# Value rows of two token tiles in the order in which the dense dot products become ready, in a streaming encoder step on one core

## The chip, the cores and the metric

One core of one Trainium2 chip runs the whole kernel. The metric is the time of one execution on the device, in microseconds (us); lower is better. A profile of one execution gives the instructions of each engine: PE (TensorE), PEld (its weight loads), DVE (VectorE), ACT (ScalarE), POOL (GpSimd), SP (SyncE); a name with q behind it is the sequencer of that engine.

## The reference, cut to what matters

A trunk layer runs for a prompt of 512 tokens and for a sample of 32 tokens. All that the change touches is the last part, a product-key expert layer:

```
expert = take(cidx, sel)                # per token and head: 16 of 16384 experts, 8 heads
gate   = softmax(sc)                    # their 16 weights
a      = einsum('td,thkd->thk', hx, u_tab[expert])     # a dot product with a row of u for each
w      = gate * gelu(a)
out    = einsum('thk,thkd->td', w, v_tab[expert])      # a weighted sum of rows of v
```

Each token thus has 128 (head, rank) slots, each with an expert number, a gate, a dot product with a row of `peer_u` (2048 floats) and a row of `peer_v` (2048 floats) to add. The sum over the slots of one token may be taken in any order.

## The kernel before, in words

Tokens are worked on in tiles of 128: tiles 0 and 1 (group 0), tiles 2 and 3 and the 32 sample tokens `QT` (group 1). After attention and routing the expert layer is done in two ways.

**Shallow (tiles 0, 1 and the sample).** POOL gathers one row of `peer_u` or `peer_v` for each of the 128 tokens by an indirect DMA (1 MB) into one of four slots (`first`, `GR = 4`). DVE waits for the slot (`arrived`), then takes a dot product (`dot_product`, L1537) or adds the weighted row to an accumulator in SBUF (`add_row`, L1545 and L1547), and frees the slot. POOL issues row n only when row n - 4 has been consumed (`gather_row`, L1700). The list `ORDER` fixes the order; it has 578 entries before `TAIL`. DVE takes them in the generator `shallow`, and `rest` runs small steps after given entries: `finish_var(0, 0)` after entry 441, and `finish_var(1, 1)` after entry `TAIL - 8`.

**Dense (tiles 2 and 3).** The dot products of all 16384 experts with the 256 tokens are computed on PE: SP streams 128 blocks of 1 MB of transposed `peer_u` through `ring` (4 buffers), `dense(t0, t1)` runs 16 matmuls for each block into two PSUM buffers, four blocks a trip, 32 trips. ACT copies each 128x256 result to `stage` and stores it to `dots_dram` (`dense_out`, L1125). Between the trips ACT does other work in a fixed order: `finish(0, 0)` after trip 13, for instance, which squares the finished tile 0 and lets `finish_var(0, 0)` on DVE go on; `finish(1, 1)` comes after all 32 trips.

**The tail.** When all blocks are stored, POOL gathers the selected dot products, 128 numbers for each slot column (`gather_dot`, L1707), and the rows of `peer_v`, one of each in turn. For each batch of 8 slots ACT copies the dot products to `wts` and takes their gelu (`dots_in`), DVE multiplies by the gates (L1652) and adds eight rows (`tail`). The accumulators of tiles 2 and 3 are `quads[0]` and `quads[1]` in PSUM; first all of tile 2, then all of tile 3. Between batches DVE finishes tile 1, the sample and tile 2 (`sample_sum`, `finish_scale`, `last_sum`).

The functions that the change touches, and what calls them, with the line numbers of the profile:

## Time and profile before

| | |
|---|---|
| median of 3 runs | 4466.67 us (4464.08 to 4466.7) |
| the profiled execution: own time, span | 4468.35 us, 4466.6 us |
| PE busy, share of the span | 3428.0 us, 77% |
| DVE | 2870.3 us, 64% |
| POOL | 1336.8 us, 30% |
| ACT | 413.6 us, 9% |
| DMA moved | 1425.25 MB, mean 319 GB/s |

The span runs from the first to the last instruction of the core; the execution's own time is 1.75 us longer. The shares are averages over stages with different limits, so the stages have to be read one by one.

### The profile page before, as it was taken

To read this page: it belongs to the slowest core of one execution; us is meant where nothing else is said; L and a number is where in the kernel's file an instruction comes from. 1 tells how busy PE (TensorE), PEld (TensorE's weight loads), DVE (VectorE), ACT (ScalarE), POOL (GpSimd) and SP (SyncE) were. 2 spreads that over 40 slices of the span, in tenths; PEclk is the share of its full clock that TensorE was granted. 3 is DMA by queue.
4 is the path that set the end of the run, shared out by engine and by line. 5 is a ranking of instruction groups with operands and counts; after the bars stand their busy time and mean duration, and the time that the engine had idled before them with its cause. 6 is when DMAs were issued, how large, how long until landed. Compare 5 with 4: busy or idle time off the path is not lost.

```text
span 4466.6 us, 40588 instructions
## 1 busy us (share of the span) xinstructions
PE 3428.0 (77%) x14534; PEld 2530.6 (57%) x14534; DVE 2870.3 (64%) x3857; ACT 413.6 (9%) x1076; POOL 1336.8 (30%) x1094
## 2 busy tenths in 40 slices
PE   9899889998979999999986899899999992000000
PEld 6566678877835546467664667677777772000000
DVE  2354443238777876766677779853655634989898
ACT  0311110000111111010000010010000001000000
POOL 0000000000025544443434412321322214767675
PEclk9999999999989998999998999999999996555555
DMA  9444555566369998989999946898999984999998
GB/s 339 175 184 182 193 195 189 191 233 246 144 262 357 387 396 321 386 345 421 419 413 410 386 161 255 329 423 350 392 424 424 424 329 190 392 377 393 372 407 348
DMA packets 238387, 1425.25 MB, mean 319 GB/s; under 512 B 34672, under 2 KB 66432, under 8 KB 69120
## 3 DMA queue, kind: packets, MB, share of 16 engines
q0 software_dynamic: 128288, 874.71, 48.3%
q1 hardware_dynamic: 68832, 501.25, 29.0%
q10 hardware_dynamic: 41120, 47.43, 3.0%
q8 instruction: 79, 1.29, 0.1%
q14 instruction: 68, 0.56, 0.0%
HBM read 1393.14 MB, written 30.18 MB: 319 GB/s over the span
## 4 chain that ended last, share of the span: by engine, by line
PE 53%; DMA 19%; DVE 14%; issue 6%; POOL 4%; DVEq 2%; PEld 1%; ACT 1%; PEldq 1%; ACTq 0%; SPq 0%; POOLq 0%
PE pq L378 52%; DMA first<-peer_v,experts 12%; DMA first<-peer_u,experts 5%; DVE pq L1547 3%; POOL first L1700 2%; DVE late L1547 2%; DMA ring<-wstream 2%; POOL got L1707 1%; PEld pq L378 1%; DVE first L1537 1%; PE pq L382 1%; DVE stage L1216 1%; DVE ring L1219 1%; ACT arena L774 1%; DVE arena L1445 1%
## 5 line engine op out<-in xcount | busy, mean ns | idle before, releaser
L378 PE MATMUL pq<-h_last,ring 128*128 128x256 f32 (+3 forms) x6688 | 1593.4, 397 | 100.6 <-issue 56.4
L378 PEld LDWEIGHTS pq<-h_last,ring 128*128 128x128 f32 (+2 forms) x6688 | 1255.2, 190 | 432.2 <-issue 136.0
L1700 POOL DMA_INDIRECT first<-peer_u,experts x288 | 463.7, 1610 | 1860.9 <-DVEq L1505 1268.2
L1700 POOL DMA_INDIRECT first<-peer_v,experts x544 | 626.2, 1151 | 1142.8 <-DVEq L1548 1065.3
L1547 DVE SCALAR_TENSOR_TENSOR late<-first,wts,late 128x2048 f32<-128x2048 f32 x254 | 597.1, 2351 | 265.3 <-DMA first<-peer_v,experts 257.2
L378 PE MATMUL pq<-first,ring 128*128 128x256 f32 (+2 forms) x3104 | 709.1, 388 | 33.0 <-DMA ring<-wstream 15.8
L1537 DVE CUSTOM_DVE_ANT_0 first<-first,late 128x2048 f32<-128x2048 f32 x256 | 582.3, 2291 | 190.9 <-DMA first<-peer_u,experts 182.3
L378 PEld LDWEIGHTS pq<-first,ring 128*128 128x128 f32 (+2 forms) x3104 | 578.7, 189 | 157.4 <-issue 44.2
L1547 DVE SCALAR_TENSOR_TENSOR pq<-first,wts,pq 128x2048 f32<-128x2048 f32 x254 | 598.2, 2355 | 58.7 <-DMA first<-peer_v,experts 46.4
L378 PE MATMUL pq<-arena,ring 128*128 128x256 f32 (+2 forms) x1216 | 302.1, 406 | 49.2 <-DVEq L1407 29.9
L774 ACT ACTIVATE arena<-pq 128x256 f32<-128x256 f32 (+12 forms) x431 | 163.4, 407 | 1662.4 <-PE pq L378 1452.3
L378 PEld LDWEIGHTS pq<-arena,ring 128*128 128x128 f32 x1216 | 230.7, 193 | 119.7 <-issue 59.3
L1707 POOL DMA_INDIRECT got<-dots_dram,at_dot x256 | 245.6, 959 | 99.1 <-issue 89.6
L1216 DVE CUSTOM_DVE_ANT_0 stage<-ring,late 128x512 f32<-128x512 f32 x256 | 176.9, 691 | 49.7 <-DMA ring<-wstream 16.6
L1403 DVE TENSOR_TENSOR arena<-arena,pq 128x256 f32<-128x256 f32 (+1 forms) x32 | 14.0, 436 | 251.9 <-ACTq L1048 250.9
L378 PE MATMUL pq<-arena 128*128 128x256 f32 (+12 forms) x592 | 159.0, 395 | 19.5 <-ACT arena L774 18.6
L1219 DVE CUSTOM_DVE_ANT_0 ring<-ring,late 128x2048 f32<-128x2048 f32 x64 | 146.7, 2292 | 7.3
L378 PE MATMUL pq<-ring,h_last 128*128 128x512 f32 (+1 forms) x288 | 140.5, 620 | 2.9 <-issue 2.9
L378 PEld LDWEIGHTS pq<-arena 128*128 128x128 f32 (+4 forms) x592 | 93.0, 193 | 81.1 <-issue 44.6
L774 ACT ACTIVATE stage<-pq 128x256 f32<-128x256 f32 x128 | 49.2, 384 | 886.3 <-PE pq L378 885.3
L1347 DVE TENSOR_TENSOR pq<-pq,cst 128x128 f32<-128x128 f32 x64 | 15.9, 294 | 178.4 <-PE pq L378 178.4
L378 PE MATMUL pq<-o_last,ring 128*128 128x288 f32 x512 | 128.4, 409 | 1.3
(158 smaller groups left out, 1842.8 us busy)
## 6 DMA issues: line engine op xcount, KB each, us to landing
ring<-wstream SPq DMA_DIRECT2D x478, 1024.0 KB, 7.3
dots_dram<-stage ACTq DMA_DIRECT2D x128, 128.0 KB, 9.0
first<-peer_v,experts POOLq DMA_INDIRECT x544, 8.0
first<-peer_u,experts POOLq DMA_INDIRECT x288, 10.1
got<-dots_dram,at_dot POOLq DMA_INDIRECT x256, 6.5
out<-arena ACTq DMA_DIRECT2D x6, 512.0 KB, 6.0
o_last<-x_t ACTq DMA_DIRECT2D x5, 576.0 KB, 7.5
first<-x_t ACTq DMA_DIRECT2D x5, 512.0 KB, 6.4
```

What stands on the lines that cost most here:

```text
L378: return nc.tensor.matmul(out, lhsT, rhs, start=start, stop=stop)
L382: return nc.tensor.transpose(out, in_, ident[0:p, 0:p])
L774: return nc.scalar.activation(out, in_, fn, **kw)
L1216: v.tensor_tensor_reduce(out=prod, in0=ring[:, sl, cc], in1=crow[:, 0, cc], scale=1.0, scalar=0.0, op0=ALU.mult, op1=ALU.add, accum_out=pa ...
L1219: v.tensor_tensor_reduce(out=ring[:, sl, :], in0=ring[:, sl, :], in1=crow[:, 1, :], scale=1.0, scalar=0.0, op0=ALU.mult, op1=ALU.add, accu ...
L1347: v.tensor_tensor(d, d, mask, ALU.add)
L1403: v.tensor_tensor(s0, s0, pb[4 * q + 2][:, 0:w], ALU.mult)
L1445: v.max_index(ind[q][:, 8:16], val[q][:, 8:16], rest[q])
L1537: v.tensor_tensor_reduce(out=row, in0=row, in1=h2, scale=1.0, scalar=0.0, op0=ALU.mult, op1=ALU.add, accum_out=wts[:, col:col + 1]).then_i ...
L1547: v.scalar_tensor_tensor(acc, row, w, acc, ALU.mult, ALU.add)
L1700: g.indirect_dma_start(out=slots[slot], out_offset=None, in_=peer_u if kind == "u" else peer_v, in_offset=bass.IndirectOffsetOnAxis(ap=exp ...
L1707: g.indirect_dma_start(out=got[:, lap, r:r + 1], out_offset=None, in_=dots_dram.rearrange("e (t o) -> (e t) o", o=1), in_offset=bass.Indir ...
```

## The change

Four things change together.

- **Order of blocks.** Block j of the dense stream holds the experts with `(i1 + 37 * i2) mod 128 = j` (`i1`, `i2` the two halves of the expert number), no longer those with `i1 = j`.
- **Order of slots.** After routing, DVE sorts the 16 experts of each token and head of tiles 2 and 3 by block (`sort_by_expert`), with their gates, and rewrites `experts` and `at_dot` (which `route` no longer writes). Batch (r, t) holds the rank-r slots of the 8 heads of tile t. PE transposes the sorted numbers, DVE takes the largest for each rank (`last_experts`, `needed_blocks`), and POOL reads from `need` how many stores a rank needs (`dots_ready`) before it gathers that batch's dot products. Batches of tiles 2 and 3 alternate for ranks 0 to 9; then come ranks 10 to 15 of tile 2, then of tile 3.
- **Where the sums lie.** Tile 2 is summed in `quads[1]`. Tile 3 is summed in SBUF (`acc_early`) up to rank 9, and copied to `quads[0]` then, which the dense blocks use until they end. The transposes and copies behind the dense blocks move from PSUM banks 4 to 7 to banks 0 to 3.
- **Gelu and the gathers.** Gelu is applied in ACT's copy of each dense block; `dots_in` is gone, and DVE multiplies the gathered numbers by the gates itself. POOL issues the dot products of batch i + 1 in pairs behind rows 4 to 7 of batch i, no longer one behind each row. `dots_dram` is filled with zeros early (`clear_dots`, eight stores of 2 MB, while group 0's attention runs). `finish_var(1, 1)` moves from entry `TAIL - 8` to batch 20.

```diff
+LAPS = 3
...
+TURN = 37
+R_ALT = 10
...
+        acc_early = arena[:, 3 * D:4 * D]
...
-        got = sb("got", [P, 2, GR])
+        got = sb("got", [P, LAPS, FB])
...
+        acc_of = {2: quads[1][:, :], 3: quads[0][:, :]}
...
-        T_H2S, T_FIN0, T_GELU_S = 8, 13, 22
+        T_H2S, T_FIN0, T_GELU_S, T_RANKED, T_LAST = 8, 13, 22, 11, 18
+        BATCHES = [(r, t) for r in range(R_ALT) for t in (2, 3)] + [(r, t) for t in (2, 3) for r in range(R_ALT, TOPK)]
         ORDER = ([("u", 0, c) for c in range(SLOTS)] + [("u", 1, c) for c in range(SLOTS)]
                  + [("v", 0, c) for c in range(SLOTS)] + [("x", 0, 0)]
                  + [("v", 1, c) for c in range(SLOTS // 2)] + [("u", QT, c) for c in range(QS)]
                  + [("v", 1, c) for c in range(SLOTS // 2, SLOTS)] + [("x", 1, 0)]
                  + [("v", QT, c) for c in range(QS)]
-                 + [("v", t, c) for t in (2, 3) for c in range(SLOTS)])
+                 + [("v", t, FB * r + e) for r, t in BATCHES for e in range(FB)])
         TAIL = len(ORDER) - DN * SLOTS
+        N_LAST, N_NEED = TAIL - 98, TAIL - 45
...
-            dense(T_H2S, TRIPS)
+            dense(T_H2S, T_RANKED)
+            pe.wait_ge(sort_ok, 1)
             pe.wait_ge(tok_ok, 6)
-            tokens_of(og[1], 0, P)
+            for t in range(DN):
+                last = tr(pb[4][:, t * P:(t + 1) * P], ranked[:, t * SLOTS:(t + 1) * SLOTS])
+            last.then_inc(last_ps, 1)
+            dense(T_RANKED, T_LAST)
+            pe.wait_ge(last_ok, 1)
+            tr(pb[5][0:DN, 0:P], last_of[:, :]).then_inc(last_ps, 1)
+            dense(T_LAST, TRIPS)
+
+            for j in range(2):
+                pe.wait_ge(a_free[j], NK // 2 + 1)
+            tokens_of(og[1], 0, P, 0)
...
+            def clear_dots(i):
+                n = NK * NK // NH
+                dst = dots_dram[n * i:n * (i + 1), :].rearrange("(a p) c -> p a c", p=P)
+                src = wts[:, 0:TD].rearrange("p (o c) -> p o c", o=1).to_broadcast([P, n // P, TD])
+                act.dma_start(dst, src).then_inc(zero_out, 16)
...
+                        clear_dots(i)
...
-                    a(stage[:, j % 2, :], pb[j % 2][:, 0:TD]).then_inc(a_free[j % 2], 1)
+                    a(stage[:, j % 2, :], pb[j % 2][:, 0:TD], ACT.Gelu).then_inc(a_free[j % 2], 1)
...
-            def dots_in(i):
...
-                    act.wait_ge(ss_in[lap], 16 * GR * (i + 1))
-                    c = 2 * SLOTS + FB * i + GR * lap
-                    a(wts[:, c:c + GR], got[:, lap, :]).then_inc(ss_free[lap], 1)
...
-                a(w, w, ACT.Gelu).then_inc(tail_ok, 1)
...
+            v.memset(wts[:, 0:TD], 0.0)
...
+            def sort_by_expert():
...
+                for t in range(DN):
+                    cols = slice((2 + t) * SLOTS, (3 + t) * SLOTS)
+                    out = ranked[:, t * SLOTS:(t + 1) * SLOTS]
+                    split(experts[:, cols])
+                    v.scalar_tensor_tensor(ex_all, ex_i2, float(TURN), ex_i1, ALU.mult, ALU.add)
+                    dve.drain()
+                    turned()
+                    v.scalar_tensor_tensor(ex_all, ex_all, float(NK), ex_i2, ALU.mult, ALU.add)
+                    dve.drain()
+                    v.scalar_tensor_tensor(heads(ex_key), heads(ex_all), float(TOPK),
+                                           iota.rearrange("p (o k) -> p o k", o=1).to_broadcast([P, PH, TOPK]), ALU.mult, ALU.add)
+                    dve.drain()
+                    v.tensor_tensor(hot_g, over_slot(ex_key), over_rank(ex_key), ALU.is_gt)
+                    dve.drain()
+                    v.reduce_sum(heads(ex_rank), hot_g, AX.X)
+                    dve.drain()
+                    v.tensor_tensor(hot_g, over_rank(ex_rank),
+                                    iota.rearrange("p (a k o) -> p a k o", a=1, o=1).to_broadcast(full), ALU.is_equal)
+                    dve.drain()
+                    v.tensor_tensor(hot_e, hot_g, over_rank(ex_all), ALU.mult)
+                    v.tensor_tensor(hot_g, hot_g, over_rank(gates[:, cols]), ALU.mult)
+                    dve.drain()
+                    v.reduce_sum(by_rank(out), hot_e, AX.X)
+                    v.reduce_sum(by_rank(gate_r), hot_g, AX.X)
+                    dve.drain()
+                    v.tensor_copy(gates[:, cols], gate_r)
+                    v.tensor_copy(experts[:, cols], out)
+                    dve.drain()
+                    split(experts[:, cols])
+                    v.tensor_scalar(ex_all, ex_i2, float(NK - TURN), None, ALU.mult)
+                    dve.drain()
+                    v.tensor_tensor(ex_all, ex_all, ex_i1, ALU.add)
+                    dve.drain()
+                    turned()
+                    v.scalar_tensor_tensor(experts[:, cols], ex_all, float(NK), ex_i2, ALU.mult, ALU.add)
+                    v.scalar_tensor_tensor(at_dot[:, t * SLOTS:(t + 1) * SLOTS], out, float(TD),
+                                           cn["token"][:, t:t + 1].to_broadcast([P, SLOTS]), ALU.mult, ALU.add)
+                    dve.drain()
+                dve.drain().then_inc(sort_ok, 1)
...
+            def last_experts():
+                dve.wait_ge(last_ps, 1)
+                v.reduce_max(last_of[:, :], pb[4][:, 0:DN * P].rearrange("p (t n) -> p t n", t=DN), AX.X)
+                dve.drain().then_inc(last_ok, 1)
+
+            def needed_blocks():
+                dve.wait_ge(last_ps, 2)
+                v.reduce_max(last_f[:, :], pb[5][0:DN, 0:P].rearrange("p (r h) -> p r h", h=PH), AX.X)
+                dve.drain()
+                v.tensor_copy(last_u[:, :], last_f[:, :])
+                dve.drain()
+                v.tensor_scalar(last_u[:, :], last_u[:, :], 8, None, ALU.logical_shift_right)
+                dve.drain()
+                v.tensor_copy(last_f[:, :], last_u[:, :])
+                dve.drain()
+                v.tensor_scalar(need[:, :], last_f[:, :], 16.0, 16.0, ALU.mult, ALU.add)
+                dve.drain().then_inc(need_ok, 1)
...
+            sort_by_expert()
...
-                  TAIL - 8: [lambda: finish_var(1, 1)]})
-
-            def tail(i):
-                dve.wait_ge(tail_ok, i + 1)
-                c = 2 * SLOTS + FB * i
-                w = wts[:, c:c + FB]
-                v.tensor_tensor(w, w, gates[:, c:c + FB], ALU.mult)
-                dve.drain()
+                  N_LAST: [last_experts], N_NEED: [needed_blocks]})
+
+            def tail(i, steps):
+                lap = i % LAPS
+                dve.wait_ge(ss_in[lap], 16 * FB * (i // LAPS + 1))
+                r, t = BATCHES[i]
+                c = t * SLOTS + FB * r
+                acc = acc_early if t == 3 and r < R_ALT else acc_of[t]
+                if t == 3 and r == R_ALT:
+                    for j in range(2):
+                        dve.wait_ge(a_free[j], NK // 2 + 1)
+                    v.tensor_copy(acc, acc_early)
+                    dve.drain()
+                v.tensor_tensor(wts[:, c:c + FB], got[:, lap, :], gates[:, c:c + FB], ALU.mult)
+                dve.drain().then_inc(ss_free[lap], 1)
                 for e in range(FB):
-                    add_row(TAIL + FB * i + e, quads[ACC[2 + i // 16]][:, :])
+                    add_row(TAIL + FB * i + e, acc)
+                    for step in steps.get(e, ()):
+                        step()
...
+            i2 = 2 * R_ALT
+            i3 = i2 + TOPK - R_ALT
+            steps = {i2: {0: [lambda: finish_var(1, 1)], 4: [lambda: finish_scale(1, 1, h2_acc[1])]}, i2 + 2: {0: [sample_sum]},
+                     i2 + 3: {0: [lambda: finish_var(2, QT)], 4: [lambda: finish_scale(2, QT, x2_tok[QT])]},
+                     i3 - 1: {FB - 1: [lambda: last_sum(2)]},
+                     i3: {3: [lambda: finish_var(3, 2)], 7: [lambda: finish_scale(3, 2, x2_tok[2])]}}
+            for i in range(len(BATCHES)):
+                tail(i, steps.get(i, {}))
...
-            def gather_dot(c):
-                lap, r = c // GR % 2, c % GR
-                if r == 0:
-                    pool.wait_ge(ss_free[lap], c // FB + 1)
-                g.indirect_dma_start(out=got[:, lap, r:r + 1], out_offset=None, in_=dots_dram.rearrange("e (t o) -> (e t) o", o=1),
-                                     in_offset=bass.IndirectOffsetOnAxis(ap=at_dot[:, c:c + 1], axis=0)).then_inc(ss_in[lap], 16)
+            def dots_ready(i):
+                r, t = BATCHES[i]
+                stores = pool.value_load(need[t - 2:t - 1, r:r + 1], min_val=16, max_val=16 * NK // 2)
+                for j in range(2):
+                    pool.wait_ge(a_st[j], stores)
+                    pool.sem_inc(dots_seen, 1)
+                pool.wait_ge(ss_free[i % LAPS], i // LAPS + 1)
+
+            def gather_dot(i, e):
+                r, t = BATCHES[i]
+                c = (t - 2) * SLOTS + FB * r + e
+                g.indirect_dma_start(out=got[:, i % LAPS, e:e + 1], out_offset=None, in_=dots_dram.rearrange("e (t o) -> (e t) o", o=1),
+                                     in_offset=bass.IndirectOffsetOnAxis(ap=at_dot[:, c:c + 1], axis=0)).then_inc(ss_in[i % LAPS], 16)
...
-            for j in range(2):
-                pool.wait_ge(a_st[j], 16 * NK // 2)
-            for c in range(FB):
-                gather_dot(c)
-            for c in range(DN * SLOTS):
-                gather_row(TAIL + c)
-                if c + FB < DN * SLOTS:
-                    gather_dot(c + FB)
+            pool.wait_ge(need_ok, 1)
+            dots_ready(0)
+            for e in range(FB):
+                gather_dot(0, e)
+            for i in range(len(BATCHES)):
+                for e in range(FB):
+                    gather_row(TAIL + FB * i + e)
+                    if i + 1 < len(BATCHES) and e >= FB // 2:
+                        if e == FB // 2:
+                            dots_ready(i + 1)
+                        gather_dot(i + 1, 2 * e - FB)
+                        gather_dot(i + 1, 2 * e - FB + 1)
...
-    for j in range(NK * NK // P):
-        put(block(x["peer_u"][0][j * P:(j + 1) * P].T))
+    second = np.arange(NK)
+    for j in range(NK):
+        put(block(x["peer_u"][0][(j - TURN * second) % NK * NK + second].T))
```

## Rows read from the trace of the kernel before

**Rows 1.** Stages: window, length, engines' busy us (instructions), clock, DMA share, GB/s

```profile
215.00:390.00 175.00, 156.86 (x648) 107.97 (x649) 99.76 (x253) 29.86 (x86) 0.00 (x0) 0.95 0.48 180
3140.00:3640.00 500.00, 474.23 (x2122) 397.47 (x2122) 297.14 (x161) 26.88 (x68) 135.73 (x127) 1.00 1.02 424
3600.00:3700.00 100.00, 95.02 (x427) 79.72 (x426) 23.47 (x10) 4.99 (x13) 12.14 (x11) 1.00 0.65 257
3758.00:4452.00 694.00, 0.00 (x0) 0.00 (x0) 625.11 (x299) 28.30 (x103) 472.79 (x500) 0.50 0.98 388
```

**Rows 2.** Timeline of DVE at two waits: start, length, instruction, [idle before <-releaser]

```profile
3079.79 2.35 DVE L1547 SCALAR_TENSOR_TENSOR late<-first,wts,late 128x2048 f32<-128x2048 f32 x1 [0.33 <-DMA first<-peer_v,experts]
3130.90 0.15 DVE L1554 TENSOR_SCALAR stat<-stat 128x1 f32<-128x1 f32 x1 [48.76 <-ACTq L1155]
...
3636.12 2.35 DVE L1547 SCALAR_TENSOR_TENSOR arena<-first,wts,arena 128x2048 f32<-128x2048 f32 x1 [2.23 <-DMA first<-peer_v,experts]
3723.98 0.15 DVE L1554 TENSOR_SCALAR stat<-stat 128x1 f32<-128x1 f32 x1 [85.52 <-ACTq L1155]
...
3757.72 2.35 DVE L1545 TENSOR_SCALAR pq<-first,wts 128x2048 f32<-128x2048 f32 x1 [2.41 <-DMA first<-peer_v,experts]
```

**Rows 3.** Timeline of ACT: first and last dense block, square of tile 0

```profile
2725.83 0.38 ACT L774 ACTIVATE stage<-pq 128x256 f32<-128x256 f32 x1 [4.88 <-PE pq L378]
...
3128.84 1.91 ACT L774 ACTIVATE arena<-late 128x2048 f32<-128x2048 f32 x1 [0.69 <-ACT stage L774]
...
3701.58 0.38 ACT L774 ACTIVATE stage<-pq 128x256 f32<-128x256 f32 x1 [6.94 <-PE pq L378]
```

**Rows 4.** Timeline of DVE in the tail: two successive gate products (L1652)

```profile
4410.41 0.17 DVE L1652 TENSOR_TENSOR wts<-wts,gates 128x8 f32<-128x8 f32 x1
...
4430.87 0.17 DVE L1652 TENSOR_TENSOR wts<-wts,gates 128x8 f32<-128x8 f32 x1
```

**Rows 5.** Groups by line, 3757 to 4452: busy us, mean ns | idle, releasers

```profile
L1547 DVE SCALAR_TENSOR_TENSOR pq<-first,wts,pq 128x2048 f32<-128x2048 f32 x254 | 598.2, 2355 | 58.7 <-DMA first<-peer_v,experts 46.4
L1700 POOL DMA_INDIRECT first<-peer_v,experts x254 | 241.6, 951 | 115.6 <-DVEq L1548 93.5 <-issue 22.1
L1707 POOL DMA_INDIRECT got<-dots_dram,at_dot x246 | 232.1, 944 | 96.1 <-issue 86.5 <-ACT wts L774 9.5
```

**Rows 6.** Timeline of DVE in routing: operations like those of the sort

```profile
2793.63 1.82 DVE L1480 TENSOR_TENSOR arena<-arena,cst 128x768 f32<-128x768 f32 x2
...
2797.43 1.81 DVE L1488 TENSOR_REDUCE arena<-arena 128x48 f32<-128x768 f32 x2
...
2864.51 0.29 DVE L1526 TENSOR_TENSOR wts<-wts,gates 128x128 f32<-128x128 f32 x1
```

**Rows 7.** The page's DMA queues, part 3: packets, MB, share of 16 engines' span

```profile
q10 hardware_dynamic: 41120, 47.43, 3.0%
```

**Rows 8.** Timeline of POOL at the start of the tail

```profile
3727.15 2.98 POOL L1700 DMA_INDIRECT first<-peer_v,experts  x1 [87.44 <-DVEq L1548]
3730.44 2.16 POOL L1700 DMA_INDIRECT first<-peer_v,experts  x1 [0.30 <-issue]
...
3752.09 0.94 POOL L1700 DMA_INDIRECT first<-peer_v,experts  x1 [0.30 <-issue]
3753.34 0.95 POOL L1707 DMA_INDIRECT got<-dots_dram,at_dot  x1 [0.30 <-issue]
```

**Rows 9.** Timeline of DVE beside the first of these

```profile
3724.50 9.76 DVE L1547 SCALAR_TENSOR_TENSOR arena<-first,wts,arena 128x2048 f32<-128x2048 f32 x4
3734.62 4.84 DVE L1547 SCALAR_TENSOR_TENSOR arena<-first,wts,arena 128x2048 f32<-128x2048 f32 x2 [0.35 <-DMA first<-peer_v,experts]
```

**Rows 10.** Timeline of POOL, one stop in the tail

```profile
3934.65 0.94 POOL L1707 DMA_INDIRECT got<-dots_dram,at_dot  x1 [9.53 <-ACT wts L774]
```

**Rows 11.** Timeline of DVE, the last rows and the last sum

```profile
4441.53 9.81 DVE L1547 SCALAR_TENSOR_TENSOR pq<-first,wts,pq 128x2048 f32<-128x2048 f32 x4 [0.63 <-DMA first<-peer_v,experts]
4451.47 2.30 DVE L1660 TENSOR_TENSOR pq<-pq,late 128x2048 f32<-128x2048 f32 x1
```

More of the change, by code:

```diff
@@ L208, in build @@
         acc_s = arena[:, D:2 * D]
+        acc_early = arena[:, 3 * D:4 * D]
+        ranked = arena[:, 5 * D:5 * D + DN * SLOTS]
+        hot_e = arena[:, D:2 * D].rearrange("p (h r k) -> p h r k", h=PH, r=TOPK)
+        hot_g = arena[:, 3 * D:4 * D].rearrange("p (h r k) -> p h r k", h=PH, r=TOPK)
+        ex_all, ex_key, ex_rank, gate_r, ex_i1, ex_i2 = (arena[:, 4 * D + n * SLOTS:4 * D + (n + 1) * SLOTS] for n in range(6))
+        ex_u, ex_v = (arena[:, 4 * D + n * SLOTS:4 * D + (n + 1) * SLOTS].bitcast(U32) for n in (6, 7))
         h_last, o_last = (x.rearrange("p k t -> p (k t)") for x in (hg[1], og[1]))
@@ L316, in build @@
         a_st = [sem(f"a_st{j}") for j in range(2)]
-        ss_in = [sem(f"ss_in{j}") for j in range(2)]
-        ss_free = [sem(f"ss_free{j}") for j in range(2)]
+        ss_in = [sem(f"ss_in{j}") for j in range(LAPS)]
+        ss_free = [sem(f"ss_free{j}") for j in range(LAPS)]
+        sort_ok, last_ps, last_ok, need_ok = sem("sort_ok"), sem("last_ps"), sem("last_ok"), sem("need_ok")
+        dots_seen = sem("dots_seen")
+        zero_ok, zero_out = sem("zero_ok"), sem("zero_out")
         s_clear = sem("s_clear")
@@ L693, in gate2_rows, with tokens_of @@
                 last.then_inc(tok_ps, 1)
-            def tokens_of(src, c0, m):
+            def tokens_of(src, c0, m, bank=4):
                 for k in range(KC):
-                    last = tr(pb[4 + k // 4][0:m, (k % 4) * P:(k % 4 + 1) * P], src[:, k, c0:c0 + m])
+                    last = tr(pb[bank + k // 4][0:m, (k % 4) * P:(k % 4 + 1) * P], src[:, k, c0:c0 + m])
                 last.then_inc(tok_ps, 1)
@@ L766, in _ @@
             for c in range(4):
-                last = mm(pb[4 + c][0:TS, :], cn["stack"][:, 0:TS], acc_s[:, c * 512:(c + 1) * 512])
+                last = mm(pb[c][0:TS, :], cn["stack"][:, 0:TS], acc_s[:, c * 512:(c + 1) * 512])
             last.then_inc(sum_ps, 1)
@@ L1174, in _ @@
                 act.wait_ge(tok_ps, 7 + n)
-                to_sbuf(x2_tok[t], rows(t))
+                to_sbuf(x2_tok[t], rows(t), bank=0)
             act.wait_ge(tok_ps, 10)
-            to_sbuf(g2b_s)
-            finish(1, 1, h2_acc[1])
-            dots_in(0)
-            dots_in(1)
-            store(1, 1, h2_acc[1])
-            for i in range(2, 8):
-                dots_in(i)
-            finish(2, QT, x2_tok[QT])
-            store(2, QT, x2_tok[QT])
-            for i in range(8, 18):
-                dots_in(i)
-            finish(3, 2, x2_tok[2])
-            store(3, 2, x2_tok[2])
-            for i in range(18, 32):
-                dots_in(i)
-            finish(4, 3, x2_tok[3])
-            store(4, 3, x2_tok[3])
+            to_sbuf(g2b_s, bank=0)
+            for n, t, y in ((1, 1, h2_acc[1]), (2, QT, x2_tok[QT]), (3, 2, x2_tok[2]), (4, 3, x2_tok[3])):
+                finish(n, t, y)
+                store(n, t, y)
             act.wait_ge(y_out, 16 * NT)
@@ L1521, in normalize_gates, with heads, over_rank, over_slot @@
                     dve.drain()
+            def sort_by_expert():
+                full = [P, PH, TOPK, TOPK]
+                iota = cn["iota"]
+                def heads(x):
+                    return x.rearrange("p (h k) -> p h k", h=PH)
+                def over_rank(x):
+                    return heads(x).rearrange("p h (o k) -> p h o k", o=1).to_broadcast(full)
+                def over_slot(x):
+                    return heads(x).rearrange("p h (k o) -> p h k o", o=1).to_broadcast(full)
+                def by_rank(x):
+                    return x.rearrange("p (r h) -> p h r", h=PH)
+                def split(ex):
+                    v.tensor_scalar(ex_u, ex, 7, None, ALU.logical_shift_right)
+                    v.tensor_scalar(ex_v, ex, NK - 1, None, ALU.bitwise_and)
+                    dve.drain()
+                    v.tensor_copy(ex_i1, ex_u)
+                    v.tensor_copy(ex_i2, ex_v)
+                    dve.drain()
+                def turned():
+                    v.tensor_copy(ex_u, ex_all)
+                    dve.drain()
+                    v.tensor_scalar(ex_u, ex_u, NK - 1, None, ALU.bitwise_and)
+                    dve.drain()
+                    v.tensor_copy(ex_all, ex_u)
+                    dve.drain()
[38 more added lines that the diff above has]
+                dve.drain().then_inc(sort_ok, 1)
@@ L1672, in sample_sum @@
                 dve.drain().then_inc(y_pre, 1)
-            after = {0: [lambda: finish_scale(1, 1, h2_acc[1])], 3: [sample_sum], 6: [lambda: finish_var(2, QT)],
-                     7: [lambda: finish_scale(2, QT, x2_tok[QT])], 15: [lambda: last_sum(2)],
-                     16: [lambda: finish_var(3, 2)], 17: [lambda: finish_scale(3, 2, x2_tok[2])]}
-            for i in range(2 * SLOTS // FB):
-                tail(i)
-                for step in after.get(i, ()):
-                    step()
+            i2 = 2 * R_ALT
[6 more added lines that the diff above has]
+                tail(i, steps.get(i, {}))
             last_sum(3)
```

42 lines of the change are left out of this document (25 added, 17 removed).

## The prediction, made before the change was run

> **What bounds the kernel now.** I read the stages first [rows 1]. From 3140 to 3640 us PE works through the dense blocks and DVE through the shallow rows; the DMA engines are full (share 1.02, 424 GB/s), PE is granted its full clock, and POOL issues 127 gathers in 500 us, so a row takes 3.94 us. From 3758 PE is idle and the tail of 256 rows fills the rest of the span. Between them, at 3600 to 3700, the DMA share is 0.65 and DVE is busy 23 us of 100: there is idle time.
>
> The timeline of DVE says what it waits for [rows 2]. At 3638.5 (3636.12 + 2.35) the rows stop, eight before the end of the shallow list, and `finish_var(1, 1)` waits 85.5 us for ACT, whose `finish(1, 1)` stands behind the last dense block at 3701.6 [rows 3]. The first tail row starts only at 3757.7. An earlier wait of 48.8 us, up to 3130.9, is of the same kind: `finish_var(0, 0)` waits for the square that ACT takes after trip 13.
>
> In the tail a batch of eight rows takes 20.46 us (4430.87 - 4410.41) [rows 4], 2.56 us a row. Three things are close together there: DVE needs 2.44 us a row (9.76 / 4) [rows 9]; a row of 1.05 MB takes 2.47 us at 424 GB/s; and POOL needs two instructions a row, each 1.25 us from start to start (3753.34 - 3752.09) [rows 8]. A batch is thus 16 x 1.25 = 20.0 us of POOL's time. That POOL has next to nothing to spare is what I build on.
>
> **The change part by part.**
>
> *The sort* is two tiles of seven operations on 128x2048 and about 23 small ones. By 0.91 us for 128x768 (1.82 / 2) a large one is 2.3 us, by 128x128 a small one 0.3 us [rows 6]: 2 x (16 + 7) = 46 us. It stands on DVE just behind 2865, where the gates are weighted [rows 6], ahead of the 54 rows to `finish_var(0, 0)`, which has 48.8 us to lose; so I take nothing for it. Without that cover it would cost up to 46 us. PE needs the sorted numbers after trip 11, by trips of (3701.6 - 2725.8) / 32 = 30 us near 3060, more than 100 us after the sort; its three transposes and DVE's reductions are single small instructions. PE's wait for `last_ok` after trip 18 falls at 3129 + 5 x 30 = 3280 [rows 3], and DVE reaches its entry at 3131 + 39 x 3.94 = 3285; a few us of PE there do not reach the end, since the end hangs on POOL.
>
> *The zero stores* write 16.8 MB in ACT's queue during group 0's first attention. That queue moved 47.43 MB in 3.0% of the span [rows 7], 354 GB/s, so 47 us of DMA; from 215 to 390 the engines are free 52% of 175 us, 91 us [rows 1]. Nothing, or 47 us if none of it were hidden.
>
> *Gelu in the eviction*: ACT is idle 6.9 us before a block's copy of 0.38 us [rows 3]. Nothing. That `dots_in` goes removes stops like the 9.5 us of POOL at 3934 [rows 10].
>
> *The start of the tail.* `finish_var(1, 1)` no longer stops DVE at 3638.5, so the last eight shallow rows take 8 x 3.94 = 31.5 us: 3670.0, against 3757.7 before. That is the gain, 88 us. Ranks do not hold it back: the largest block number among 1024 sorted lists of 16 spread evenly over 128 blocks is about 0.35 of the blocks for rank 0 (0.65^16 = 1/1024), and at 3670 about 0.97 are done. Batch 0 still shares the DMA engines with the last blocks: 31.5 us and some for its burst, to 3705.
>
> *A batch.* POOL now issues rows 0 to 3, then row 4, a register read, two dot products, row 5, two more, and so on. From row 4 to the next batch's row 0 lie 4 rows and 8 dot products, 12 x 1.25 = 15.0 us, and the read. With four slots, the next row 4 waits until that row 0 is consumed: 0.94 us for its instruction, 4.49 us until it lands (3727.15 + 2.98 to 3734.62) [rows 8, 9], 2.44 us on DVE, 0.30 us to issue. So a batch takes 23.2 us plus the read, though POOL's own work is 20.0. Before, rows went out evenly and no such burst stood in the loop. For the read (and the waits and increments around it) no row exists: between nothing, since POOL's present waits leave its gap at 0.30 us, and the 2.98 us of its slowest gather here [rows 8]; I take one plain instruction, 0.94 us. A batch: 24.1 us.
> The Trainium skill (DMA: Bandwidth & Descriptors, § Latency and other measured facts) gives a floor of about 600 ns for a register load from memory; by that the sum would be 11 us less. No row shows it.
>
> *Tile 3 in SBUF.* Where DVE adds row after row with both inputs in SBUF, POOL's gather takes 2.16 to 2.98 us and one is finished for each addition, 2.47 us apart with its gap; where DVE adds into PSUM the same gather takes 0.94 [rows 8, 9], over the whole tail 0.951 in the mean [rows 5]. Tile 3's early batches add into SBUF. Of eight additions the first runs while POOL waits for the slot; seven hold up one POOL instruction each, 2.47 - 1.25 = 1.22 us: 8.5 us for each of ten batches. Bounds: nothing, or 16 x 1.22 = 19.5.
> The Trainium skill (SBUF — State Buffer, § Who interferes with whom) has the rule: two SBUF inputs on DVE contend with a GpSimd instruction that reads SBUF. The same section says that `tensor_tensor` did not stall DMAs when probed; by that the 85 us would be absent. The trace speaks for the rule.
>
> **Sum.** 3705 + 19 early batches x 24.1 (458) + 10 x 8.5 (85) + 12 late batches x 24.1 (289), less 3.6 for the last, which has no dot products to issue; plus eight full-width operations of DVE that stand between late rows, 2.3 to 2.35 us each (19), and 15.3 from the last row's end to the end of the span (4466.6 - 4451.3) [rows 11]: 4568. The execution lasts 1.75 us longer than its span, and the median lies 1.7 below the profiled time, so this is the time to set beside 4466.67: 4568 us, 2.3% slower. Break-even is a batch of 23.6 us after batch 0.
>
> **Rivals.**
> *Faster.* POOL's order is hidden and rows keep 2.56 us: 3670 + 256 x 2.56 (655) + 11 for the eight rows beside the dense stream + 19 + 15 = 4370. For it: POOL's 20.0 us still fit under 20.46. Against: this needs the next row 0 in flight while POOL is busy with dot products, and in order it can't be. It decides once a batch falls under 23.6 us, SBUF penalty included.
> *Burst without port.* Sums in SBUF don't slow POOL more than now: 4568 - 85 = 4483, or 4454 with a free register read; within half a percent of no change. Against: [rows 8, 9].
> *A dear register read.* At 2.98 us, 31 x 2.04 = 63 us more: 4631.
> *The change's aim fails.* If ranks weren't ready, the tail would begin at 3704 and eight early rows be lost, some 20 to 30 us: 4595. Nothing speaks for it.
>
> **Chances and range.** Forecast, with its variants of the read and the rank, 4530 to 4640: 0.70. Burst without port: 0.12. Faster: 0.12. Later than 4640: 0.06. The range 4455 to 4640 holds the first two. A measurement tells 0.2% (9 us) from no change: faster 0.13, same 0.05, slower 0.82.
>
> **What would show it.** Right: DVE adds tail rows from about 3670; POOL's gathers take above 2 us while DVE adds into the arena, and 0.94 in batches of tile 2; gate products of late batches lie about 24 us apart, pairs of early batches 55 to 60; the DMA share in the tail falls to about 0.8; no stop at `finish_var(1, 1)`. Wrong: batches near 20.5 us, or DVE waiting for dot products rather than rows, or a sort that pushes `finish_var(0, 0)` far past 3131.

## The result, and the profile after

The changed kernel takes 4534.55 us (median of 4 runs, 4526.3 to 4545.02) against 4466.68 us for the kernel before on the same chip (4 runs): a ratio of 1.015, 95% interval 1.0131 to 1.0169. It is slower, as forecast, by 68 us where 101 were forecast, and inside the range. The execution that was profiled took 4526.3 us.

The windows of the changed kernel, columns as in [rows 1], first the stretch of the zero stores, the dense stage, the passage to the tail and two stretches of the tail:

```profile
215.00:390.00 175.00, 157.15 (x655) 107.07 (x656) 99.80 (x253) 29.15 (x86) 0.00 (x0) 0.97 0.75 273
3140.00:3640.00 500.00, 474.00 (x2121) 397.10 (x2120) 297.19 (x167) 35.85 (x75) 128.50 (x126) 1.00 1.02 424
3600.00:3700.00 100.00, 86.48 (x378) 72.09 (x377) 59.69 (x29) 4.61 (x12) 49.33 (x43) 0.95 0.93 375
3800.00:4200.00 400.00, 0.00 (x0) 0.00 (x0) 278.17 (x132) 0.00 (x0) 293.53 (x232) 0.50 0.82 306
4200.00:4500.00 300.00, 0.00 (x0) 0.00 (x0) 243.48 (x121) 4.61 (x7) 185.26 (x188) 0.50 0.91 341
```

The passage has closed up: DVE is busy 60 us of the 100 from 3600 to 3700, where it was 23. The tail has got thinner: a DMA share of 0.82 at 306 GB/s where it was 0.98 at 388 [rows 1]. The zero stores raised the share from 0.48 to 0.75 between 215 and 390, and PE and DVE are busy there for as long as before.

DVE's timeline shows the two places where it used to stop [rows 2]:

```profile
3116.82 0.15 DVE L1660 TENSOR_SCALAR stat<-stat 128x1 f32<-128x1 f32 x1 [5.67 <-ACTq L1186]
...
3653.50 2.35 DVE L1653 SCALAR_TENSOR_TENSOR arena<-first,wts,arena 128x2048 f32<-128x2048 f32 x1 [1.36 <-DMA first<-peer_v,experts]
3660.69 0.23 DVE L1767 TENSOR_TENSOR wts<-got,gates 128x8 f32<-128x8 f32 x1 [4.84 <-DMA got<-dots_dram,at_dot]
3665.89 2.35 DVE L1651 TENSOR_SCALAR pq<-first,wts 128x2048 f32<-128x2048 f32 x1 [4.97 <-DMA first<-peer_v,experts]
```

The wait at the first `finish_var` is 5.67 us, not 48.76: the sort, 45.2 us from 2858.35 to 2903.58, has gone into it. The 85.5 us at the second are gone, and the first tail row starts at 3665.89, not 3757.72: 91.8 us of head start.

The tail spends more than that. POOL's timeline over one batch of tile 2 and the beginning of one of tile 3 (L1818 gathers a row, L1832 a dot product):

```profile
3887.87 0.93 POOL L1818 DMA_INDIRECT first<-peer_v,experts  x1 [2.18 <-DVEq L1654]
3889.11 0.95 POOL L1832 DMA_INDIRECT got<-dots_dram,at_dot  x1 [0.30 <-issue]
...
3902.86 0.94 POOL L1818 DMA_INDIRECT first<-peer_v,experts  x1 [0.30 <-issue]
...
3911.11 0.94 POOL L1818 DMA_INDIRECT first<-peer_v,experts  x1 [2.29 <-DVEq L1654]
3912.35 2.60 POOL L1832 DMA_INDIRECT got<-dots_dram,at_dot  x1 [0.30 <-issue]
3915.26 2.30 POOL L1832 DMA_INDIRECT got<-dots_dram,at_dot  x1 [0.31 <-issue]
3917.87 2.16 POOL L1818 DMA_INDIRECT first<-peer_v,experts  x1 [0.30 <-issue]
```

From row 4 (3887.87) to the next batch's row 0 (3902.86) lie 14.99 us, twelve instructions of 1.25; from there to the next row 4 (3911.11) 8.25 us, the time until row 0 has landed and been consumed. Together 23.24 us. The read of the register stands between row 4 and the dot product behind it, and the gap there is the same 0.30 us as everywhere. From 3908 on DVE adds in SBUF, and POOL's instructions from 3912 last 2.16 to 2.60 us instead of 0.94. DVE's timeline beside them:

```profile
3914.38 7.29 DVE L1653 SCALAR_TENSOR_TENSOR arena<-first,wts,arena 128x2048 f32<-128x2048 f32 x3 [0.25 <-DMA first<-peer_v,experts]
```

The gate products (DVE, L1767) give the batch lengths, to compare with the 20.46 us of [rows 4]:

```profile
3882.51 0.17 DVE L1767 TENSOR_TENSOR wts<-got,gates 128x8 f32<-128x8 f32 x1
...
3907.71 0.17 DVE L1767 TENSOR_TENSOR wts<-got,gates 128x8 f32<-128x8 f32 x1
...
3937.54 0.17 DVE L1767 TENSOR_TENSOR wts<-got,gates 128x8 f32<-128x8 f32 x1
...
4465.43 0.17 DVE L1767 TENSOR_TENSOR wts<-got,gates 128x8 f32<-128x8 f32 x1
4488.68 0.17 DVE L1767 TENSOR_TENSOR wts<-got,gates 128x8 f32<-128x8 f32 x1
```

25.20 us for a batch of tile 2, 29.83 for one of tile 3, 23.25 for a late one. Eight pairs from 3773.33 to 4211.21 average 54.74 us.

### The profile page after: what moved, and what is told of

Its sections match the earlier page's. It is cut to its first block, busy times and chain, and to the rows that moved or that the text cites. A ratio compares the mean times of both kernels' runs of the same rounds, so it can differ in the third digit from the quotient of the medians.

```text
span 4524.5 us, 40761 instructions
## 1 busy us (share of the span) xinstructions
PE 3419.7 (76%) x14537; PEld 2525.3 (56%) x14537; DVE 2914.6 (64%) x3917; ACT 403.3 (9%) x987; POOL 1433.7 (32%) x1094
## 4 chain that ended last, share of the span: by engine, by line
PE 37%; DMA 25%; DVE 14%; POOL 11%; issue 8%; DVEq 2%; PEld 1%; ACT 1%; PEldq 1%; ACTq 0%; POOLq 0%; SPq 0%
PE pq L396 36%; DMA first<-peer_v,experts 14%; DMA first<-peer_u,experts 10%; POOL got L1832 6%; POOL first L1818 5%; DVE late L1653 3%; DVE first L1643 3%; DVE pq L1653 2%; DMA ring<-wstream 2%; PEld pq L396 1%; DVE stage L1234 1%; PE pq L400 1%; DVE ring L1237 1%; DVE arena L1465 1%; DVE arena L1458 1%
## 5 line engine op out<-in xcount | busy, mean ns | idle before, releaser
L1818 POOL DMA_INDIRECT first<-peer_u,experts x288 | 460.9, 1600 | 1849.4 <-DVEq L1520 1259.4
L1818 POOL DMA_INDIRECT first<-peer_v,experts x544 | 652.6, 1200 | 1136.8 <-DVEq L1654 1019.0
L1653 DVE SCALAR_TENSOR_TENSOR pq<-first,wts,pq 128x2048 f32<-128x2048 f32 x175 | 412.1, 2355 | 105.6 <-DMA first<-peer_v,experts 94.5
L1653 DVE SCALAR_TENSOR_TENSOR arena<-first,wts,arena 128x2048 f32<-128x2048 f32 x110 | 258.7, 2352 | 156.3 <-DMA first<-peer_v,experts 153.0
L1832 POOL DMA_INDIRECT got<-dots_dram,at_dot x256 | 318.9, 1246 | 79.1 <-issue 79.1
L396 PE MATMUL pq<-ring,cT 128*2 128x128 f32 x1024 | 119.4, 276 | 9.1 <-ACT cT L802 6.6
```

Source lines behind the costliest of these rows:

```text
L396: return nc.tensor.matmul(out, lhsT, rhs, start=start, stop=stop)
L1653: v.scalar_tensor_tensor(acc, row, w, acc, ALU.mult, ALU.add)
L1818: g.indirect_dma_start(out=slots[slot], out_offset=None, in_=peer_u if kind == "u" else peer_v, in_offset=bass.IndirectOffsetOnAxis(ap=exp ...
L1832: g.indirect_dma_start(out=got[:, i % LAPS, e:e + 1], out_offset=None, in_=dots_dram.rearrange("e (t o) -> (e t) o", o=1), in_offset=bass. ...
```

## The experiments

The theory: two costs in the tail eat the head start. POOL issues four rows without dot products and then two dot products behind each of four rows (the burst), and tile 3's sum stands in SBUF until rank 9, which holds up POOL's gathers. The rivals are that one of them alone does it, that the register read does, or that what was moved ahead of the tail does. Ratios are to the kernel before, timed on the same chip.

**One gather behind every row.** `e1_even` undoes the burst alone.

```diff
-                    if i + 1 < len(BATCHES) and e >= FB // 2:
-                        if e == FB // 2:
+                    if i + 1 < len(BATCHES):
+                        if e == 0:
                             dots_ready(i + 1)
-                        gather_dot(i + 1, 2 * e - FB)
-                        gather_dot(i + 1, 2 * e - FB + 1)
+                        gather_dot(i + 1, e)
```

> The changed kernel with one dot-product gather behind every row again, all else as changed. Theory A (two losses: the burst of twelve POOL instructions in the loop of four slots, and the port that sums in SBUF keep from POOL): late batches fall from 23.4 to about 20.5 us, pairs of early batches from 55 to about 50, the time from 4535 to about 4495. Theory B (the burst alone): every batch near 20.5 us, about 4350. Theory C (the port alone): no change, 4535.

Measured 4478.01 us, ratio 1.0023 (1.001 to 1.0035): 57 us of the loss are the burst's. Early pairs fall to 51.7 us (mean of eight from 3771.12 to 4184.43), the shortest late batch to 20.45.

**Sums in PSUM.** `e2_psum` undoes the SBUF sum alone: all of tile 2, then all of tile 3, which needs `quads[0]` only from batch 16 on.

```diff
-R_ALT = 10
+R_ALT = 0
...
-                    v.tensor_copy(acc, acc_early)
-                    dve.drain()
...
-            steps = {i2: {0: [lambda: finish_var(1, 1)], 4: [lambda: finish_scale(1, 1, h2_acc[1])]}, i2 + 2: {0: [sample_sum]},
-                      i2 + 3: {0: [lambda: finish_var(2, QT)], 4: [lambda: finish_scale(2, QT, x2_tok[QT])]},
+            steps = {6: {0: [lambda: finish_var(1, 1)], 4: [lambda: finish_scale(1, 1, h2_acc[1])]}, 8: {0: [sample_sum]},
+                     9: {0: [lambda: finish_var(2, QT)], 4: [lambda: finish_scale(2, QT, x2_tok[QT])]},
```

> The changed kernel with all ranks of tile 2 first, summed in quads[1], then all of tile 3, summed in quads[0]; no sum in SBUF; the finishing steps of tile 1 and the sample at batches 6 to 9. Theory A: POOL's gathers take 0.94 us in the whole tail, all batches about 23.3 us, ten times 8.5 us less, about 4450. Theory B: no change, 4535. Theory C: about 4375.

Measured 4453.8 us, ratio 0.997 (0.9953 to 0.9987): 81 us of the loss are SBUF's, against 85 in the prediction. The edit also changes the order of the batches and of the finishing steps, which `e5_both_sbuf` leaves as they are. Its gathers of dot products, over 3690 to 4250, are back at 0.94 us:

```profile
L1830 POOL DMA_INDIRECT got<-dots_dram,at_dot x184 | 173.9, 945 | 57.0 <-issue 57.0
```

**Twice as many sums in SBUF.** `e5_both_sbuf` goes the other way: tile 2's early sums stand in SBUF too.

```diff
-        acc_early = arena[:, 3 * D:4 * D]
+        acc_early = {2: arena[:, 4 * D:5 * D], 3: arena[:, 3 * D:4 * D]}
...
-                acc = acc_early if t == 3 and r < R_ALT else acc_of[t]
-                if t == 3 and r == R_ALT:
+                acc = acc_early[t] if r < R_ALT else acc_of[t]
+                if r == R_ALT:
```

> The changed kernel (4534.6), but the early sums of tile 2 stand in SBUF as well. Theory A (DVE's two SBUF inputs hold up POOL's instructions): ten more batches lengthen from about 25 to about 29.5 us, so about +45 us, 4580; by the term as the prediction sized it (8.5 us each) +85, 4620. Also one copy of 128x2048 (about 2.4 us). Rival B (tile 3's batches are longer because of what comes before or behind them, not because of where the sum stands): 4537. The gather of dot products takes above 2 us in all twenty early batches by A.

Measured 4619.83 us, ratio 1.0336 (1.0313 to 1.0358): 85 us more for ten more batches, 8.5 each. The size that the prediction gave the term was right, and the 45 us, read off from where a batch of tile 3 begins and ends, was not: part of what tile 3's batch costs POOL shows in the batch of tile 2 behind it. The same groups over the same stretch, first the changed kernel, then this one:

```profile
L1832 POOL DMA_INDIRECT got<-dots_dram,at_dot x164 | 225.5, 1375 | 50.0 <-issue 50.0
```

```profile
L1832 POOL DMA_INDIRECT got<-dots_dram,at_dot x141 | 244.0, 1731 | 43.0 <-issue 43.0
```

The mean of such a gather goes 945, 1375, 1731 ns with none, half and all of the early batches in SBUF.

**No register read.** `e7_no_read` takes 28 of the 32 reads away: from batch 4 on POOL waits for all the stores, which are done by then.

```diff
-                stores = pool.value_load(need[t - 2:t - 1, r:r + 1], min_val=16, max_val=16 * NK // 2)
+                if i < 4:
+                    stores = pool.value_load(need[t - 2:t - 1, r:r + 1], min_val=16, max_val=16 * NK // 2)
+                else:
+                    stores = 16 * NK // 2
```

> The changed kernel, but from batch 4 on POOL reads no number of stores from memory and waits for all of them, which are done by then. 28 of 32 reads go. Theory A (the read costs nothing that is seen, which is where the prediction's 29 us too many came from): 4534 +- 5. Rival B (the read costs 0.94 us or more and something else is shorter than predicted): 4534 - 28 x 0.94 = 4508 or lower.

Measured 4533.39 us (4531.78 to 4538.32), ratio 1.0148 (1.0128 to 1.0169): the reads cost nothing that can be measured.

**A longer sort.** `e6_long_sort` spends the cover that the sort lies under.

```diff
-                    v.tensor_tensor(hot_g, over_slot(ex_key), over_rank(ex_key), ALU.is_gt)
-                    dve.drain()
+                    for _ in range(8):
+                        v.tensor_tensor(hot_g, over_slot(ex_key), over_rank(ex_key), ALU.is_gt)
+                        dve.drain()
```

> The changed kernel, but one large operation of the sort is done eight times over for each tile, which gives the same numbers: 2 x 7 x about 2.35 us = 33 us more on DVE in front of the shallow rows. Theory A (the sort is hidden by the wait at the first finish_var, of which 5.7 us were left in the changed kernel): about 33 - 6 = 27 us later, 4561, and no wait of DVE at that place. Rival B (there is other slack behind it, in the DMA engines or at the end of the dense blocks, or rows wait for transfers there): 4535 to 4540.

Measured 4558.01 us, ratio 1.0202 (1.0179 to 1.0225): 23.5 us later. DVE no longer waits at that `finish_var`, and the last shallow row starts at 3681.54 instead of 3653.50, 28.0 us later, but 8.8 us of these lie ahead of the sort, which begins at 2867.19 in this execution and at 2858.35 in the other. So 19 to 24 us of the 33 arrive. The wait took up its 5.7 us, and some 4 to 8 us more were absorbed elsewhere, which was not followed: the sort was hidden for the most part by that wait, not by it alone.

**The old kernel without its stop.** `e4_old_moved` takes the kernel before and only moves the stop: `finish_var(1, 1)` from eight rows before the end of the shallow list to the second tail batch, and ACT's `finish` behind `dots_in(1)`.

```diff
-            rest({x0 + 56: [lambda: finish_var(0, 0)], x0 + 60: [lambda: finish_scale(0, 0, h2_acc[0])],
-                  TAIL - 8: [lambda: finish_var(1, 1)]})
+            rest({x0 + 56: [lambda: finish_var(0, 0)], x0 + 60: [lambda: finish_scale(0, 0, h2_acc[0])]})
...
-            after = {0: [lambda: finish_scale(1, 1, h2_acc[1])], 3: [sample_sum], 6: [lambda: finish_var(2, QT)],
+            after = {1: [lambda: finish_var(1, 1)], 2: [lambda: finish_scale(1, 1, h2_acc[1])], 3: [sample_sum], 6: [lambda: finish_var(2, QT)],
```

> The kernel before with one edit: finish_var(1, 1) and ACT's finish of tile 1 move behind the first two batches of the tail, so that the last eight shallow rows don't wait for ACT. If that wait was worth what I took: the shallow rows end near 3670, the first tail row comes some 15 us after the last dense block instead of 56, and the time falls by about 40 us to 4427. If the wait was covered by the dense blocks anyway: 4467.

Measured 4448.06 us, ratio 0.9945 (0.9928 to 0.9962). The first tail row starts 36 us earlier, and 20 reach the end, where 40 were expected; where the other 16 go was not followed. The rest of the stop has moved: POOL asks for the first dot product only behind the last store, and the dot products then go through ACT, where `dots_in(0)` stands behind the copies of the token tiles. POOL's and DVE's timelines:

```profile
3702.69 0.95 POOL L1707 DMA_INDIRECT got<-dots_dram,at_dot  x1 [49.21 <-issue]
...
3711.43 0.94 POOL L1707 DMA_INDIRECT got<-dots_dram,at_dot  x1 [0.30 <-issue]
```

```profile
3721.49 0.17 DVE L1652 TENSOR_TENSOR wts<-wts,gates 128x8 f32<-128x8 f32 x1 [53.79 <-ACT wts L774]
3721.74 2.35 DVE L1546 TENSOR_SCALAR pq<-first,wts 128x2048 f32<-128x2048 f32 x1
```

The changed kernel's first tail row is 56 us earlier still. Most of that is the order of blocks and slots: there POOL gathers the first dot product at 3641.95 already, 61 us earlier. ACT's part is smaller. The last of the eight gathers ends at 3712.37 and the gate product comes 9.1 us later, where it comes 2.8 us after the last gather in the changed kernel (3657.93 to 3660.69); so gelu in the eviction, which takes ACT out of the dot products' way, is worth some 6 us of the head start by this estimate, where the prediction put it at nothing.

**Both undone.** `e3_both` has the even order and the sums in PSUM, the edits of `e1_even` and `e2_psum` together.

> Both edits: even order of the gathers and no sum in SBUF. Theory A: batches near 20.5 us, the whole head start of the tail remains, about 4370 (2% below the kernel before). Theories B and C: 4350 to 4375 as well; were it above 4450, something else than these two would hold the tail.

Measured 4416.26 us, ratio 0.9873 (0.9856 to 0.9891): faster than both kernels, but 46 us short. Most batches take 20.4 to 21.7 us; one takes 63.74. DVE's and then ACT's timeline:

```profile
3845.00 0.15 DVE L1660 TENSOR_SCALAR stat<-stat 128x1 f32<-128x1 f32 x1 [40.93 <-ACTq L1186]
```

```profile
3676.65 0.38 ACT L802 ACTIVATE stage<-pq 128x256 f32<-128x256 f32 x1 [7.58 <-issue]
...
3704.96 0.38 ACT L802 ACTIVATE stage<-pq 128x256 f32<-128x256 f32 x1 [27.93 <-issue]
...
3793.24 0.38 ACT L802 ACTIVATE stage<-pq 128x256 f32<-128x256 f32 x1 [87.90 <-remote]
...
3818.55 0.39 ACT L802 ACTIVATE stage<-pq 128x256 f32<-128x256 f32 x1 [24.93 <-remote]
```

The last dense block is copied at 3818.55 (3699.22 in the changed kernel), and `finish(1, 1)` behind it makes DVE wait. The DMA queues from 3680 to 3780 of this run, as in [rows 7] (q0 holds POOL's gathers, q10 ACT's stores):

```profile
q0 software_dynamic: 6846, 40.77, 100.9%
q10 hardware_dynamic: 288, 0.26, 0.8%
```

The gathers alone fill the engines. In the changed kernel q0 takes 80.6% of the same stretch, and ACT idles 9.57 to 16.16 us ahead of its last blocks where here it is 24.93 to 87.90.

ACT may reuse a stage buffer only when the store from it has landed, but the stores are not what is late. The one issued at 3705.51 has moved all its 144 packets between 3704 and 3712, beside the gathers:

```profile
q10 hardware_dynamic: 144, 0.13, 4.8%
```

PE is late. PE's timeline:

```profile
3705.93 9.24 PE L396 MATMUL pq<-h_last,ring 128*128 128x256 f32 x32 [21.88 <-issue]
3795.45 8.85 PE L396 MATMUL pq<-h_last,ring 128*128 128x256 f32 x32 [80.27 <-issue]
```

The trace has the end of the first of these two blocks only at 3793.14, where PE raises the semaphore that ACT's copy at 3793.24 waits for, and the `pe.drain()` behind it lasts 84.09 us; in the dense stage (2800 to 3600) each recorded one lasts 4.08. The block's matmuls are drawn earlier because their ends are modelled. What held PE no row shows.

**The stop put later.** `e8_late_finish` is `e3_both` with the first `finish_var` of the tail at batch 12.

```diff
-            steps = {6: {0: [lambda: finish_var(1, 1)], 4: [lambda: finish_scale(1, 1, h2_acc[1])]}, 8: {0: [sample_sum]},
-                     9: {0: [lambda: finish_var(2, QT)], 4: [lambda: finish_scale(2, QT, x2_tok[QT])]},
+            steps = {12: {0: [lambda: finish_var(1, 1)], 4: [lambda: finish_scale(1, 1, h2_acc[1])]}, 13: {0: [sample_sum]},
+                     14: {0: [lambda: finish_var(2, QT)], 4: [lambda: finish_scale(2, QT, x2_tok[QT])]},
```

> Tile order all of 2 then all of 3, sums in PSUM, one gather of a dot product behind each row (as in the run with both, 4416), and the first finish_var of the tail behind batch 12 instead of 6 (sample_sum 13, second finish 14). Theory A (what was left there was the 41 us stop of DVE, which waited for ACT, which waited for the last dense blocks, which POOL's gathers had kept from their share of the DMA engines): 4375, with no batch above 25 us; the last dense blocks still come late, near 3800. Rival B (the late dense blocks also hold back the ranks of dot products, or the stop moves elsewhere): 4400 to 4416.

Measured 4418.83 us, ratio 0.9881 (0.9856 to 0.9906). My theory that the stop only stood too early fell: it moved, 40.4 us at batch 12 in place of 40.9 at batch 6, since the last dense blocks moved too, as ACT's timeline shows:

```profile
3719.44 0.38 ACT L802 ACTIVATE stage<-pq 128x256 f32<-128x256 f32 x1 [37.95 <-issue]
...
3809.13 0.38 ACT L802 ACTIVATE stage<-pq 128x256 f32<-128x256 f32 x1 [89.31 <-remote]
...
3897.95 0.38 ACT L802 ACTIVATE stage<-pq 128x256 f32<-128x256 f32 x1 [88.44 <-issue]
...
3942.05 2.07 ACT L802 ACTIVATE h_last<-pq 128x512 f32<-128x512 f32 x4 [43.72 <-remote]
```

While the gathers flow, a block comes through only every 88 us or so, and ACT gets on to its next copies only when DVE has stopped, at about 3934, and the gathers with it.

**The dense blocks first.** `e9_dense_first` is `e8_late_finish` with a wait of POOL's behind batch 0's rows, until all dense blocks have been stored; `e10_copies_first` waits there instead until ACT has copied the token tiles as well.

```diff
             for i in range(len(BATCHES)):
+                if i == 1:
+                    for j in range(2):
+                        pool.wait_ge(a_st[j], 16 * NK // 2)
                 for e in range(FB):
```

```diff
             for i in range(len(BATCHES)):
+                if i == 1:
+                    pool.wait_ge(tok_ok, 10)
                 for e in range(FB):
```

> The kernel with the late finish (4418.8), but POOL waits behind batch 0's rows until all dense blocks have been stored. Theory A (POOL's steady gathers keep the stores of the last dense blocks from landing, and ACT and PE behind them): the last dense block is copied near 3700 instead of 3898, the stop of 40 us at the finish_var goes, POOL loses 15 to 25 us: 4395 to 4405. Rival B (the blocks are late for another reason, such as ACT's or PE's own order): the last block stays beyond 3800, and the hold makes it 4430 or later.

> As the run with the dense blocks first, but POOL waits behind batch 0's rows until ACT has also copied the last token tiles out of PSUM. Theory A: those copies end near 3725 instead of 3972; POOL loses 30 to 40 us, and no stop stands at the finish_var: 4410 to 4420. If ACT's copies are still held back behind the dense blocks in the other run (stop of over 20 us at the finish_var there), this one is the faster of the two.

Measured 4401.1 us, ratio 0.9857 (0.983 to 0.9884), and 4411.19 us, ratio 0.9884 (0.9857 to 0.9911). In the first POOL stands still for 22.31 us, the last dense block is copied at 3719.64 instead of 3897.95, and no batch but the one with the hold (41.52 us) is above 26.5. POOL's and ACT's timelines of `e9_dense_first`:

```profile
3722.66 0.94 POOL L1816 DMA_INDIRECT first<-peer_v,experts  x1 [22.31 <-DMA dots_dram<-stage]
```

```profile
3719.64 0.39 ACT L802 ACTIVATE stage<-pq 128x256 f32<-128x256 f32 x1 [6.94 <-PE pq L396]
...
3731.07 2.02 ACT L802 ACTIVATE o_last<-pq 32x512 f32<-32x512 f32 x4 [2.72 <-PE pq L400]
3791.34 2.07 ACT L802 ACTIVATE o_last<-pq 128x512 f32<-128x512 f32 x4 [58.24 <-issue]
```

POOL's gathers in flow, with what hangs on them, are therefore what kept the last dense blocks back: withheld for 22 us, the blocks come on time. The reason in the expectation, stores that can't land, does not hold, by the packets above. By what way PE is held is not shown. The hold also stopped DVE's additions into PSUM (19.8 us without a row from 3708), and no run takes these and the gathers apart. The longer hold, 38.0 us, buys nothing, since nothing waits for the later copies before batch 12. The two intervals overlap; both lie well below 1.

## Why the prediction was right, and where a term was off

*What would show it* came: tail rows from 3666, gathers above 2 us beside sums in SBUF, pairs of 55 us, a DMA share of 0.82, no stop at `finish_var(1, 1)`.

*The sort and the zero stores at nothing*: right for the sort, which was put at 46 us and took 45.2; the longer sort cost 23.5 us as soon as the cover was spent. No run leaves the zero stores out. The first dense block comes at 2711.57 to 2733.00 in the profiles of the kernels that have them and at 2725.83 and 2723.77 in the two without, so no cost of theirs stands out.

*The head start*: put at 88 us, measured 91.8 by the clock. But 14 us of these lie before the dense stage, whose first block comes at 2711.57 here and at 2725.83 in the profile before; as it comes anywhere up to 2733.00 in kernels that are the same up to there, that is no gain of the change. Counted from that block the head start is 77.6 us. The shallow rows end where they were put (3670.1 by this count, against 3670.0), but the first tail row does not follow at once, as the 88 us took it: DVE waits 4.84 us for dot products and 4.97 us for the row. The end of batch 0, 3689.78 by the clock and 3704.0 by this count, was put at 3705.

*The batch*: right in its build. Fifteen us from row 4 to the next row 0, and 8.17 from there to the next row 4, were measured as 14.99 and 8.25. POOL's order costs 57 us with the sums as they are (4534.55 - 4478.01); with sums in PSUM 37.5 (4453.8 - 4416.26) and some 40 more that the stop in the faster kernel hides (40.93 us, an estimate), beside 31 x (23.2 - 20.46) = 85 by the prediction's lengths.

*The register read*: **the term that was mis-sized.** It was taken as 0.94 us, one plain instruction, 31 times: 29 us. The gap in which it stands is 0.30 us like the others in most batches and never above 0.61, and 28 reads fewer changed the time by 1.2 us, less than the runs differ. With the read at its lower bound the sum is 4568 - 29 = 4539, against 4534.55 measured. "Nothing" was the lower bound in the prediction, and the row that it named, POOL's present waits at a gap of 0.30, was the nearer one. The trace shows why. The loads are instructions of POOL's sequencer (count, then least, median and longest time in ns):

```profile
L1823 POOLq TENSOR_LOAD <-need x32: 291/301/569, 3640.3 to 4469.0; - x32
```

The one behind row 4 at 3887.87 begins at 3887.64, and all that belongs to the read is done by 3888.34, while that row's gather runs until 3888.80. So the read lies beside a gather and not between two. The Trainium skill (DMA: Bandwidth & Descriptors, § Latency and other measured facts) states a floor of about 600 ns for such a load. The loads measured here are shorter, and the measurement decides.

*Tile 3 in SBUF*: right in place and size, 8.5 us a batch. Two batches of 23.2 and 8.5 are 54.9 us; the pairs take 54.74. Undone it gave 81 us, doubled it cost 85.3, where 85 stood in the sum. The count was right as well: from 3689.78 to 4211.21, the time of ten batches in SBUF, 70 of POOL's gathers last above 1.2 us, seven a batch, 2.34 us in the mean. That is 1.4 us more than 0.945, where the prediction took 1.22. The rule of the Trainium skill (SBUF — State Buffer, § Who interferes with whom), that two SBUF inputs on DVE contend with a GpSimd instruction that reads SBUF, agrees with the trace: with the accumulator moved to PSUM, and the additions, their number and their rate of 2.35 us unchanged, the gather goes back to 0.945 us.

*The rivals.* The faster one (4370, batches of 2.56 us a row) fails for both reasons at once: with either of the two costs alone undone the kernel stands at 4478 or 4454, within half a percent of the kernel before. "Burst without port" gave 4483, or 4454 with a free register read, and is what `e2_psum` undoes down to: 4453.8. That the two agree to the microsecond is luck, since that kernel's ten runs lie between 4437 and 4472. The dear register read (4631) is out, and ranks did not hold back the tail, whose first dot products came 4.84 us late.

What the prediction didn't see is a third cost that shows only when the first two are gone: while POOL issues without a pause, PE ends the last dense blocks late (the last is copied at 3897.95 in `e8_late_finish`, at 3719.64 with the hold), and what waits behind them comes late with them. Its 4370 left that out, and no run got there; 4401.1 is the best, 65 us (1.4%) below the kernel before and 133 below the changed one.

## What to carry to other kernels

When an engine has no time to spare (here POOL, 20.0 us of 20.46), its order decides: the same sixteen instructions cost 20.5 us spread evenly and 23.2 in a burst, because with four slots the burst leaves no row in flight. Before moving an accumulator from PSUM to SBUF, count the gathers that POOL issues meanwhile: seven of eight additions with both inputs in SBUF held up one of them, by 1.4 us. And when work is pulled forward over the end of another stage, see what it holds up there: a wait that is put later (batch 6 to batch 12) can move along with its cause, where a hold of 22 us at the cause removed a stop of 40. And before a wait is put down to a transfer, look whether its packets have moved.

## What the hardware showed unexpectedly

Gathers from POOL that filled the DMA engines (40.80 MB from 3680 to 3780 in `e8_late_finish`) did not keep a store of 128 KB from ACT's queue out: the store issued at 3719.99 has moved its 144 packets by 3728, with 97% of the engines' time on the gathers. In the kernel before such a store landed 1.7 us after its issue with the engines free (3680 to 3720) and 9.0 us in the median of all 128. Yet PE stood for some 80 us at a time beside these gathers (80.27 us in `e3_both`, 79.39 in `e8_late_finish`).

With POOL's gathers in flow there are also pauses behind the dense blocks in which nothing that the program asks for is late: ACT's 43.72 us before 3942 in `e8_late_finish`, ACT's 58.24 us before 3791 in `e9_dense_first`, where PE pauses 54.84 us beside it. With the gathers held a little longer, in `e10_copies_first`, the same step of PE follows after 2.18 us. In these stretches the queue that the profile names "instruction" shows one packet or a few; that these engines were waiting for their own instructions fits, but was not tried and stays open.
